# Index scores summed on GpSimd, and the selection's rounds dealt out anew over the slots

**Profile.** How to read it: one execution, slowest core, us unless ns; L and a number is a source line. 1 busy time by engine, 2 the same in 40 slices (tenths; PEclk the granted TensorE clock), 3 DMA queues, 4 the chain that set the end, 5 groups by cost and what they waited for, 6 DMA issues and landing times. The chain is left out here.

```text
span 3373.9 us, 40862 instructions
## 1 busy us (share of the span) xinstructions
PE 3098.1 (92%) x16598; PEld 2510.7 (74%) x16622; DVE 1383.3 (41%) x2845; ACT 916.8 (27%) x1571; POOL 792.2 (23%) x322
## 2 busy tenths in 40 slices
PE   5997888778999979999999989999969999999997
PEld 4875455558878968888888747888869788888886
DVE  4038799973323262222222544123554332222226
ACT  3224455552123131111111242024432321211211
POOL 3110000102220143332223432231111232322323
PEclk8997798888999989999999999999979999999999
DMA  5224100031310111111111130100031111111112
GB/s 129 63 70 150 49 1 1 1 96 69 112 57 25 39 57 44 43 50 50 50 50 50 40 144 27 49 29 28 2 106 63 40 55 50 50 50 50 50 42 95
DMA packets 178760, 187.76 MB, mean 56 GB/s; under 512 B 24731, under 2 KB 147483, under 8 KB 178236
## 3 DMA queue, kind: packets, MB, share of 16 engines
q1 hardware_dynamic: 169696, 174.05, 16.6%
q10 hardware_dynamic: 8924, 11.74, 1.1%
HBM read 172.09 MB, written 13.68 MB: 55 GB/s over the span
## 5 line engine op out<-in xcount | busy, mean ns | idle before, releaser
L2677 POOL TENSOR_TENSOR weights_parts<-weights,weights_parts 128x2048 fp32r<-128x2048 f32 (+3 forms) x97 | 436.8, 4503 | 1169.8 <-ACT weights_parts L1371 1169.8
L734 PE MATMUL psum<-x_cols_parts,weights_parts 128*128 128x512 f32 x1552 | 608.9, 392 | 23.4 <-POOL weights_parts L2677 13.2
L736 PE MATMUL psum<-x_cols_parts,weights_parts 128*128 128x512 f32 x1552 | 607.2, 391 | 0.0
L736 PE MATMUL psum<-weights_parts,region_parts 128*128 128x512 f32 (+1 forms) x1120 | 410.3, 366 | 0.0
L734 PEld LDWEIGHTS psum<-x_cols_parts,weights_parts 128*128 128x128 f32 x1552 | 293.7, 189 | 87.6 <-issue 11.8
L734 PE MATMUL psum<-weights_parts,region_parts 128*128 128x512 f32 x864 | 337.5, 391 | 6.9 <-DVE region_parts L2631 5.8
L736 PEld LDWEIGHTS psum<-x_cols_parts,weights_parts 128*128 128x128 f32 x1552 | 293.6, 189 | 61.4
L735 PE MATMUL psum<-weights_parts,region_parts 128*128 128x512 f32 x864 | 337.1, 390 | 0.0
L1371 ACT ACTIVATE weights_parts<-weights 128x2048 fp32r<-128x2048 f32 (+2 forms) x98 | 181.8, 1855 | 560.4 <-DMA region<-in_bup_h_dram 143.0
L734 PE MATMUL psum<-weights_parts,x_cols_parts 128*128 128x256 f32 (+1 forms) x832 | 240.3, 289 | 8.9 <-DVE wide_parts L2133 3.4
L735 PE MATMUL psum<-wide_parts,weights_parts 128*128 128x512 f32 x616 | 241.1, 391 | 0.0
(11 more groups left out here) (372 smaller groups left out, 5080.8 us busy)
## 6 DMA issues: line engine op xcount, KB each, us to landing
weights<-in_ada_w_dram SPq DMA_DIRECT2D x24, 1024.0 KB, 5.3
weights<-in_ffn_up_w_dram SPq DMA_DIRECT2D x42, 512.0 KB, 4.5
weights<-in_w_up_dram SPq DMA_DIRECT2D x16, 1024.0 KB, 5.1
weights<-in_w_down_dram SPq DMA_DIRECT2D x16, 1024.0 KB, 5.1
weights<-in_m_in_w_dram SPq DMA_DIRECT2D x12, 1024.0 KB, 5.3
weights<-in_ffn_down_w_dram SPq DMA_DIRECT2D x10, 1024.0 KB, 5.0
weights<-in_xa_wkv_dram SPq DMA_DIRECT2D x4, 2048.0 KB, 8.1
weights<-in_m_in_w_dram SPq DMA_DIRECT2D x3, 2048.0 KB, 8.4
```

What stands on the lines that cost most here:

```text
L734: pe.matmul(o, lhsT=a_hi, rhs=b_hi, start=(first and i == 0), stop=False)
L736: m = pe.matmul(o, lhsT=a_lo, rhs=b_hi, start=False, stop=(last and i == len(terms) - 1))
L2677: pool.tensor_tensor(WLO[buf][:, 0:width], WRAW[buf][:, 0:width], WHI[buf][:, 0:width], ALU.subtract).then_inc(s("w_lo"), 1)
```

**Old kernel.**

- median of three runs: 3375.65 us (3374.2 to 3386.87)
- the profiled execution: 3375.73 us, of which the span from first to last instruction is 3373.9 us
- TensorE's mean granted clock: 0.955 of full speed
- busy over the span: PE, PEld, DVE, ACT, POOL: 3098.1, 2510.7, 1383.3, 916.8, 792.2 us

**Task.**

```python
dots = einsum('bqhd,bsd->bqhs', iqb, ik) * (IDX_DIM ** -0.5)
score = einsum('bqh,bqhs->bqs', iwb, relu(dots))      # 8 index heads, weighted and summed
score = where(causal, score, NEG_INF)
_, idx = top_k(score, 256)                            # ties go to the lower index
logits = einsum('bqhc,bqkc->bhqk', ql, c_kv[idx]) + bias
out = softmax(logits) @ c_kv[idx]
```

**Patch.** The weighted sum of the index heads moves from VectorE to GpSimd for all blocks but the first that picks (whose sums, ahead of the slots, stay where they are). VectorE did it in one instruction a head; GpSimd does it in two: a multiply of the relu by its weight in place, then an add to the score, with a semaphore between them (`ix_w`). GpSimd's work is written slot by slot: in slot 6 first the scaling of the windowed probabilities (`normalise`), then the index sum, and after the sum of slot 7 the causal corner. The first sum of a block waits until the mask that used the same score buffer is done. The selection's steps are dealt out as five in each of slots 0 to 5, two in slot 6 and none in slot 7, all in the block before their own. The change of one bit of the limit becomes a tensor_scalar with the changed bits as its scalar operand, in place of a scalar_tensor_tensor.

```diff
+ROUNDS = (5, 5, 5, 5, 5, 5, 2, 0)
...
-    m, r = (n + 2, 0) if i == NH - 1 else (n + 1, 4 * i + 4)
-    return (m, r, r + 2, r + 4) if picking(m) else None
+    m, a = n + 1, sum(ROUNDS[:i])
+    return (m, a, a + (ROUNDS[i] + 1) // 2, a + ROUNDS[i]) if picking(m) else None
...
-                    mark(dve.scalar_tensor_tensor(limit_i, limit_i, 1 << (b - 1), over_i, ALU.bitwise_xor, ALU.bitwise_xor))
+                    mark(dve.tensor_scalar(limit_i, limit_i, 1 << (b - 1), over_i, ALU.bitwise_xor, ALU.bitwise_xor))
...
-                if n + 2 > FIRST and picking(n + 2):
-                    index_sum(n + 2, i)
...
-            causal(FIRST)
-            for m in range(NT):
-                if m > FIRST and picking(m):
-                    causal(m)
+            def index_sum(k, h):
+
+                b = ORDER[k]
+                L, at = (b + 1) * P, NH * (k - FIRST) + h
+                v, u = score[:, k % 2, 0:L], RL[:, h % 2, 0:L]
+                for c in range((L - 1) // BW + 1):
+                    job = ("ix", k, h, c)
+                    pool.wait_ge(u_free[U_BANK[job]], U_AT[job] + 1)
+                if h == 0:
+                    if k >= FIRST + 2:
+                        pool.wait_ge(s("picked"), k - FIRST - 1)
+                    pool.tensor_scalar(v, u, iwt[:, b, 0:1], 0.0, ALU.mult, ALU.add).then_inc(s("ix_s"), 1)
+                else:
+                    pool.tensor_scalar(u, u, iwt[:, b, h:h + 1], 0.0, ALU.mult, ALU.add).then_inc(s("ix_w"), 1)
+                    pool.wait_ge(s("ix_w"), (NH - 1) * (k - FIRST - 1) + h)
+                    pool.wait_ge(s("ix_s"), at)
+                    pool.tensor_tensor(v, v, u, ALU.add).then_inc(s("ix_s"), 1)
+
+            def normalise(m):
+
                 w0 = P if ORDER[m] == 0 else 0
                 pool.wait_ge(s("a_d"), m + 1)
                 for h in (0, 4):
                     pool.tensor_tensor(SB[:, h:h + 4, w0:], SB[:, h:h + 4, w0:], over_last(den[:, h:h + 4], 2 * P - w0), ALU.mult).then_inc(s("a_r"), 1)
+
+            causal(FIRST)
+            for n, i in A_SLOTS:
+                if i == 6 and 0 <= n + 1 < NT:
+                    normalise(n + 1)
+                if n + 2 > FIRST and picking(n + 2):
+                    index_sum(n + 2, i)
+                    if i == NH - 1:
+                        causal(n + 2)
```

More of the change, by code:

```diff
@@ L2074, in window_sum, with first_sum @@
                 dve.reciprocal(den, den).then_inc(s("a_d"), 1)
[L2076 to L2080, removed]
-                else:
[L2082 to L2090, removed]
+            def first_sum(h):
+                b = ORDER[FIRST]
+                L, v = (b + 1) * P, score[:, FIRST % 2, 0:(b + 1) * P]
+                dve.wait_ge(s("ix0_e"), h + 1)
+                if h == 0:
+                    dve.tensor_scalar(v, RL[:, 0, 0:L], iwt[:, b, 0:1], None, ALU.mult).then_inc(s("ix_s"), 1)
+                else:
+                    dve.wait_ge(s("ix_s"), h)
+                    dve.scalar_tensor_tensor(v, RL[:, h % 2, 0:L], iwt[:, b, h:h + 1], v, ALU.mult, ALU.add).then_inc(s("ix_s"), 1)
             for h in range(NH):
-                index_sum(FIRST, h)
+                first_sum(h)
             dve.wait_ge(s("attn_in"), 16 * 7)
```

**After the run.** Change in run time: +0.45%.

The changed kernel took 3393.34 us (median of 6 runs, 3383.75 to 3403.42) against 3378.03 for the kernel before in the same session: 1.0045 times as long, 95% interval 1.0025 to 1.0065. So it is slower by some 15 us; 3381 was forecast, with a range up to 3399, and no change beyond half a per cent as the likeliest case. Its profiled execution took 3392.66 us, with a span of 3390.9.

What follows compares the result with a forecast made beforehand. PE bounds each block's head, VectorE its tail. Terms: sums and rounds -5.4, heads +1, scaling's waits -3, collision +11, change of a bit +1.5, together +5.1 on 3375.73, so 3381 us; range 3363 to 3399.

Steps and rivals of the forecast that it cites:

- a collision twice as dear: Upper bound of the mask's collision in n=2 to 5: multiplies as dear as adds, all in full, 22 us against 11.
- heads: Mask's end to slot 2's windowed scores: PE covers most of VectorE's work; about 1 us late at 384 keys, +1 (0 to 4).
- index sums out of the tails: Tails of n=2 to 5: each loses four VectorE sums, at 0.92, 0.83, 0.71 and 0.60 us a sum.
- a round more in each tail: Behind slot 2's windowed scores, 19 rounds instead of 18: 1.63, 1.50, 1.37, 1.23 and 1.10 us for n=2 to 6.
- new change of a bit, scaling's waits: Five tails: tensor_scalar over 94 rounds +1.5 us (0 to 4.7); VectorE's waits under normalise go, -3 (-2.5 to -5).
- instructions held by GpSimd's work: Masks of n=2 to 5: GpSimd's adds delay VectorE's two-input instructions, two adds a mask in full, +11 us (0 to 22).
- reciprocal waits for ACT in slot 6: No such wait was forecast in slot 6; the prediction expected the reciprocal to wait for ACT's exponential in slot 7.
- The tail as VectorE's alone: From slot 2's windowed scores to the next mask VectorE sets the time, so its savings count there until PE stops waiting.
- The sums did not miss the mask: Rival: GpSimd's sums fall outside the mask, so the collision's 11 us drop out: 3370 us, chance 0.20.
- the multiply was short: Rival claimed the opposite: GpSimd's multiply costs about twice an add and collides with the mask: 3403 us, chance 0.15.
- PE did not speed up: Rival claimed the opposite: relieved VectorE also shortens the heads, gaining all the sums: about 3343 us, chance 0.08.
- step 0 did not wait for the causal corner: Rival claimed step 0 waits for GpSimd's chain through ix_c, some 2 us more in each of five blocks: 3391 us, chance 0.05.

**Why the prediction came out as it did.**

Its time was 12 us low, inside its range, on the side that it leaned to. That the range held is in part luck: its upper end came mostly from a collision twice as dear (22 us), and what filled it was heads of 4.9 us, a dearer change of a bit, and a wait that the sum didn't have. The terms, against the same terms of the trace after (VectorE's time from start to start by line, over the five tails, and the heads as a whole):

```
                                        forecast   measured
index sums out of the tails               -12.2      -13.6
a round more in each tail                  +6.8       +5.8
new change of a bit, scaling's waits       -1.5       +3.7
instructions held by GpSimd's work        +11         +9.8
reciprocal waits for ACT in slot 6          0         +4.4
heads                                      +1         +4.9
```

- **Sums and rounds** were right in size. By its own rule of 0.09 us off the duration the forecast's prices would be 0.845, 0.73 and 0.62 where it has 0.83, 0.71 and 0.60, 0.2 us in all. The forecast's -12.2 and +6.8 are its -5.4 taken apart, and the measured +5.8 leaves the round's own change of a bit to its row.
- **The collision** was the right mechanism, shown by the hold of the sums behind the mask. The size came out near by luck: the forecast's 11 us were meant for the mask, which has 6.5 of the 9.8. Where it falls was half wrong: L2025 (1.5 us in all), L2018 (1.9) and L2014 (0.8) were named, L2027 and L2031 never held. But 3.3 us lie on the window's maximum (L2066, L2069), and 2.3 on L2019 and L2021, which have one tensor input: L2019 took 1.58 us at 640 keys, where it takes 0.55 alone. The Trainium skill (SBUF — State Buffer, "Who interferes with whom") says that VectorE shares its second pair of ports with GpSimd as an exclusive lock, which an instruction with two SBUF inputs takes, and a tensor_scalar in a two-port mode too, but not the form that writes its accumulator. The rows agree with each: L2019, which alone goes at 0.53 ns an element where the counts need 1.04, is of the second kind, the counts (L2007) kept their length, and the one-element L2012 was never held.
- **The change of a bit** was mis-sized: 54 ns more, not 16, for each of the 90 in the tails (the prediction counts 94) is 4.9 us, just above its upper bound. The prediction did not see that the old form would be held beside GpSimd's sums: with the old dealing it took 8.2 us more in the tails than the new one, of which the time shows little.
- **The tail as VectorE's alone** is the step that failed. "A head that PE sets and a tail that VectorE sets" took no account of where VectorE itself waits in a tail. Its reciprocal in slot 6 needs ACT's exponential. A sum and two rounds had covered that; with one round ahead VectorE stood there 4.4 us, a term that the forecast put at nothing. PE's longer wait at the bank isn't what decides it: with GpSimd's sums, the old dealing and the new change of a bit the bank's wait is 3.2 us, less than before, and the reciprocal of slot 6 waits 4.8; with the rounds alone, where a sum still stands ahead of the reciprocal, it is 13.0, and the reciprocal of slot 6 doesn't wait. What the longer wait at the bank and the lower clock behind it add to the time by themselves isn't shown.
- **The heads** failed by the same cut in two. PE covers VectorE in 1-2 (49.0 us in every kernel with four rounds a slot, n=2's clock apart) and just so in 0-1 with four rounds (42.2 to 42.5; 41.5 where n=2's clock was higher, 53.1 where step 0 waited for held sums). With five the distance is VectorE's: 0.98 us more at 640 keys, and in 2-3, which VectorE paced already, 0.97 us more in each of four blocks: a round's 1.5 and five longer bits, less the sum. The forecast's count, 12 rounds up to slot 2 where there had been 13, looked at the head's end, not at what each slot passes on to PE. Of the 4.9 us, 2.4 are the first stretch of n=2, and stay open.
- **The parts don't add up.** The dealing alone cost 18 us, the sums with the new change of a bit gave 4, and both together cost 15; yet taking away the collision in slots 6 and 7 alone gave back 10 of these 15, and taking away the dealing all of them. So what either costs depends on the other.
- **The rivals.** The sums did not miss the mask, the multiply was short, PE did not speed up, and step 0 did not wait for the causal corner (0.3 us). The last shows what it costs only where the sums are held: 4.6 us in slot (2, 7).
- **Open** is a part outside the five blocks: of the 16.9 us between the two profiled executions 14.8 lie in them, 3.4 the other way ahead of the first mask and 5.5 behind the last one, where single executions of the kernels tried differ by 7. Open is also why the clock in the first stretch of n=2 is now 0.90, now 0.8 in kernels that differ little there; the differences of 4 to 6 us between the kernels with the old dealing hang on it.

**What to carry to other kernels.**

Cut a stage at every point where one engine passes something to another, not only at its ends: between two such points the slower engine sets the pace, and a task moved from a slot with slack to one without costs its full length, whatever the engine's mean busy share. Before work is taken away ahead of a wait, look what covered that wait. Work given to GpSimd is free only beside VectorE's instructions that it doesn't hold, here the counts and the one-element tensor_scalar: look first which others, however small, would run beside it. A one-input form can take one out of the way, as the change of a bit here, but only if it has one element or writes its accumulator, as far as these rows go. And an added wait of PE may cost more than its length, when the clock falls after it.

**What the runs showed of the hardware that had not been expected.**

- GpSimd waits for VectorE too: the causal corner, 0.29 us alone, took 1.55 us in slot (3, 7) beside the scan of the mask, and ended 0.09 us after it.
- A multiply by a column on GpSimd costs 590 ns at 384 and 1016 at 896 elements, so 0.83 ns an element and some 270 ns ahead of it. The Trainium skill (GPSIMD Engine Reference, section 3.1) has 1.03 cycles an element, which is 0.86 ns at 1.2 GHz: the rows agree on the slope; the fixed part is what the estimate of 0.66 us lacked.
